# One queue for the prefix's tokens and conditioning weights, scores among the V and G tiles, retention in halves, two semaphores for the S5 matrices

### What does this kernel compute?

```python
mod = (silu(c) @ w_ada + b_ada)[:, None, :]
sh1, sc1, g1, sh2, sc2, g2 = split(mod, 6)
h = rms_norm(x, norm1_w) * (1.0 + sc1) + sh1
q, k, v, g, u = split(h @ w_in, ...)              # 4 heads of 256; u has 1024 columns
q, k = rotary(q), rotary(k)
ret_out = silu(g) * head_group_norm(retention(q, k, v), ret_norm_w)   # scores, decay, state of the prefix
ssm = s5_scan(u, ...)                             # 64 groups of 16 channels, 64 complex states each
ssm_g = gelu(ssm)
ssm_out = ssm_g * sigmoid(ssm_g @ w_glu + b_glu)
x = x + g1 * (concat([ret_out, ssm_out]) @ w_out)
h = rms_norm(x, norm2_w) * (1.0 + sc2) + sh2
gate, up = split(h @ w_gate_up, 2)
return rms_norm(x + g2 * ((silu(gate) * up) @ w_down))
```

### What does the change do?

Tokens of the prefix are issued by GpSimd, in the queue of the weights, in the order x0, x1, A0, x2, x3, A1 and so on, into seven buffers and not three. The S5 matrix blocks start after A2 on TensorE; loads of A5 to U0 stand elsewhere among the C-power blocks. Tokens of the main half wait for A7 and not for U0. `mats` has one semaphore for w1 and one for cl and T, and w1 is fetched after the S products and not after the outputs. Scores are issued two pieces after each of the VG tiles 1 to 6. Retention, group norm and gate come in two halves, after QK tiles 3 and 5. The state copy comes first in its iteration on ScalarE.

```diff
+    t.xs += [m(f"xs{i}", [128, D]) for i in range(3, 7)]
...
-LATE = {2: 6, 5: 7}
+LATE = {1: 7}
...
 def sp_program(nc, d, t, s):
...
-    landed(e, s, "U", 0)
-    e.wait_ge(s.pe_ada, 7)
+    landed(e, s, "A", 7)
     for i in range(8, 16):
         tokens(i)
...
         if cc >= 2:
-            e.wait_ge(s.pe_y, 4 * (cc - 1))
+            e.wait_ge(s.pe_S, 4 * (cc - 1))
...
-        e.dma_start(out=t.w1[i][:], ...).then_inc(s.d_mat[i], 16)
+        e.dma_start(out=t.w1[i][:], ...).then_inc(s.d_w1[i], 16)
+        if cc >= 2:
+            e.wait_ge(s.pe_y, 4 * (cc - 1))
...
 def pool_program(nc, d, t, s):
...
-    load(0)
-    tokens_landed(2)
-    load(1)
-    tokens_landed(5)
-    load(2)
+    for a in range(3):
+        tokens(2 * a); tokens(2 * a + 1)
+        load(a)
...
-    tokens_landed(7)
-    load(3)
+    tokens(6); tokens(7)
+    load(3); load(4)
...
-    for cc in range(5):
-        c_powers(cc)
-        load(4 + cc)
-    c_powers(5); c_powers(6)
-    c_powers(7)
+    c_powers(0); c_powers(1)
+    load(5)
+    c_powers(2); c_powers(3)
+    load(6)
+    c_powers(4)
+    load(7)
+    c_powers(5)
+    load(8)
+    c_powers(6); c_powers(7)
...
 def pe_program(nc, d, t, s):
...
-    for a, tiles, blocks in ((0, (0,), ()), (1, (1, 2, 3), ()), (2, (4, 5), ()), (3, (6, 7), ()), (4, (), ()),
-                             (5, (), (0,)), (6, (), (1, 2)), (7, (), (3, 4))):
-        for i in tiles:
-            normed(i)
+    for a, blocks in enumerate(((), (), (0,), (1,), (2, 3), (4,), (5,), (6,))):
+        if a < 4:
+            normed(2 * a); normed(2 * a + 1)
+        ada(None, a)
         for cc in blocks:
             s5_matrices(cc)
-        ada(None, a)
-    s5_matrices(5)
...
-            e.wait_ge(s.d_mat[cc % 2], 160 * (cc // 2 + 1))
+            e.wait_ge(s.d_w1[cc % 2], 16 * (cc // 2 + 1))
...
+        if k % 4 == 0:
+            e.wait_ge(s.d_ct[cc % 2], 144 * (cc // 2 + 1))
...
-            if j == 3 and h:
-                retention(h - 1)
+            if j in (3, 5) and h:
+                retention(h - 1, (j - 3) // 2)
...
+            if 1 <= j < 7:
+                scores(h, (2 * j - 2, 2 * j - 1))
         for a in ADA_VG[h]:
             ada(r, a)
             r += 1
-        scores(h)
...
 def act_program(nc, d, t, s):
...
+        if (kind, i) in (("KV", 10), ("KV", 26), ("U", 17)):
+            state({10: 0, 17: 1, 26: 2}[i])
         s5_first(r)
...
 def dve_program(nc, d, t, s):
...
+    magnitudes()
     normed(0)
+    turns()
+    normed(1)
     e.wait_ge(s.d_cond, 48)
     ada(0)
-    normed(1); normed(2)
-    magnitudes()
-    normed(3)
+    input_matrices()
+    normed(2); normed(3)
     ada(1)
-    turns()
+    b_powers(0)
...
```

More of the change, by code:

```diff
@@ L131, in place @@
     t.xs.append(m("xs2", [128, D]))
+    m = Map(nc, zone + 32768)
+    t.xs += [m(f"xs{i}", [128, D]) for i in range(3, 7)]
     m = Map(nc, ring + 16384 * (SLOT["A", 8] % 3))
-    t.xm = [m(f"xm{i}", [128, D]) for i in range(2)] + t.xs[2:]
+    t.xm = [m(f"xm{i}", [128, D]) for i in range(2)] + t.xs[2:3]
     m = Map(nc, vb)
@@ L249, in slots @@
         return [nc.alloc_semaphore(f"{name}{i}") for i in range(k)]
-    s.d_ring = slots("d_ring", 3); s.d_xs = slots("d_xs", 3); s.d_st = slots("d_st", 2); s.d_mat = slots("d_mat", 2)
+    s.d_ring = slots("d_ring", 3); s.d_xs = slots("d_xs", 7); s.d_xm = slots("d_xm", 3); s.d_st = slots("d_st", 2); s.d_w1 = slots("d_w1", 2); s.d_ct = slots("d_ct", 2)
     s.d_xres = slots("d_xres", 8); s.d_q = slots("d_q", 1)
@@ L344, with token_sem, tokens_landed @@
 XB = (3, 4, 5)
-LATE = {2: 6, 5: 7}
+LATE = {1: 7}
 def token_tile(t, i):
-    return (t.xs if i < 8 else t.xm)[i % 3]
+    return t.xs[i % 7] if i < 8 else t.xm[i % 3]
+def token_sem(s, i):
+    return s.d_xs[i % 7] if i < 8 else s.d_xm[i % 3]
+def tokens_landed(e, s, i):
+    e.wait_ge(token_sem(s, i), 16 * (i // 7 + 1 if i < 8 else (i - 8) // 3 + 1))
 def normed_out(e, s, j):
@@ L403, in sp_program @@
     e.dma_start(out=t.cT[:], in_=d.cT[:]).then_inc(s.d_c, 16)
[L405 to L414, removed]
     for x, y in ((t.Are, d.A_re), (t.Aim, d.A_im), (t.dtt, d.LS)):
@@ L417, in sp_program @@
     e.dma_start(out=t.E[:], in_=d.E.rearrange("p (a b) -> p a b", b=32)).then_inc(s.d_lam, 16)
-    for i in range(3, 6):
-        tokens(i)
+    for x, y in ((t.n1w, d.n1w), (t.n2w, d.n2w), (t.badaT, d.b_adaT)):
+        e.dma_start(out=x[:], in_=y[:]).then_inc(s.d_cond, 16)
     for x, y in ((t.Bre, d.B_re), (t.Bim, d.B_im), (t.Cre, d.C_re), (t.Cim, d.C_im)):
         e.dma_start(out=x[:], in_=y.rearrange("p (a b) -> p a b", b=16)).then_inc(s.d_s5, 16)
-    tokens(6); tokens(7)
     for x, y in ((t.pmask, d.pmask), (t.tri, d.tri), (t.rnw, d.rnw), (t.bglu, d.bglu), (t.kscale, d.kscale), (t.vdecay, d.vdecay)):
@@ L433, in store, with tokens @@
         e.dma_start(out=d.ks[cc], in_=t.ko[i][:]).then_inc(s.d_st[i], 16)
+    def tokens(i):
+        if i >= 9:
+            e.wait_ge(s.pe_ada, 7)
+        if i >= 11:
+            e.wait_ge(s.n1_xn, i - 2)
+        e.dma_start(out=token_tile(t, i)[:], in_=d.xm[(i - 8) * 128:(i - 7) * 128, :]).then_inc(token_sem(s, i), 16)
     for cc in range(6):
         store(cc)
-    landed(e, s, "U", 0)
-    e.wait_ge(s.pe_ada, 7)
+    landed(e, s, "A", 7)
     for i in range(8, 16):
@@ L447, in mats @@
         if cc >= 2:
-            e.wait_ge(s.pe_y, 4 * (cc - 1))
+            e.wait_ge(s.pe_S, 4 * (cc - 1))
         else:
             e.wait_ge(s.tz, 2)
-        e.dma_start(out=t.w1[i][:], in_=d.w1s[cc].rearrange("p (a r n) -> p a r n", a=4, r=2)).then_inc(s.d_mat[i], 16)
-        e.dma_start(out=t.cl[i][:], in_=d.cls[cc].rearrange("p r (a b) -> p r a b", a=4)).then_inc(s.d_mat[i], 16)
+        e.dma_start(out=t.w1[i][:], in_=d.w1s[cc].rearrange("p (a r n) -> p a r n", a=4, r=2)).then_inc(s.d_w1[i], 16)
+        if cc >= 2:
+            e.wait_ge(s.pe_y, 4 * (cc - 1))
+        e.dma_start(out=t.cl[i][:], in_=d.cls[cc].rearrange("p r (a b) -> p r a b", a=4)).then_inc(s.d_ct[i], 16)
         for k in range(8):
-            e.dma_start(out=t.T[i][16 * k:16 * k + 16, :, 0:(k + 1) * 16], in_=d.ks[cc, :, :, (7 - k) * 16:128]).then_inc(s.d_mat[i], 16)
+            e.dma_start(out=t.T[i][16 * k:16 * k + 16, :, 0:(k + 1) * 16], in_=d.ks[cc, :, :, (7 - k) * 16:128]).then_inc(s.d_ct[i], 16)
     mats(0); mats(1)
@@ L513, in load, with tokens @@
         e.dma_start(out=t.ring[q % 3][:], in_=w).then_inc(s.d_ring[q % 3], 16)
-    def tokens_landed(i):
-        e.wait_ge(s.d_xs[i % 3], 16 * (i // 3 + 1))
+    def tokens(i):
+        if i == 7:
+            e.wait_ge(s.n1_xn, 1)
+        e.dma_start(out=token_tile(t, i)[:], in_=d.xp[i * 128:(i + 1) * 128, :]).then_inc(token_sem(s, i), 16)
     e.dma_start(out=t.identb[:], in_=d.ident[:]).then_inc(s.d_identb, 16)
-    load(0)
-    tokens_landed(2)
-    load(1)
-    tokens_landed(5)
-    load(2)
+    for a in range(3):
+        tokens(2 * a); tokens(2 * a + 1)
+        load(a)
     e.dma_start(out=t.Dd[:], in_=d.Ddiag[:]).then_inc(s.d_Dd, 16)
-    tokens_landed(7)
-    load(3)
+    tokens(6); tokens(7)
+    load(3); load(4)
     e.wait_ge(s.d_s5, 64)
@@ L555, in c_powers @@
         e.tensor_tensor(t.CLb[cc % 2][1][:], x[:], y[:], op=ALU.subtract).then_inc(s.clb, 1)
-    for cc in range(5):
-        c_powers(cc)
-        load(4 + cc)
-    c_powers(5); c_powers(6)
-    c_powers(7)
-    tokens_landed(13)
+    c_powers(0); c_powers(1)
[7 more added lines that the diff above has]
+    c_powers(6); c_powers(7)
+    tokens_landed(e, s, 13)
     load(10)
@@ L644, in rotary, with gate @@
         e.tensor_tensor(dst[:, 1, c], t.rt[3][:], t.rt[1][:], op=ALU.add).then_inc(s.rot_out, 1)
-    def gate(h):
-        for tt in range(8):
+    def gate(h, half):
+        for tt in range(4 * half, 4 * half + 4):
             i = 8 * h + tt
@@ L667, in pool_program @@
         rotary(4 * h); rotary(4 * h + 1)
-        gate(h - 1)
-        rotary(4 * h + 2); rotary(4 * h + 3)
+        gate(h - 1, 0)
+        rotary(4 * h + 2)
+        gate(h - 1, 1)
+        rotary(4 * h + 3)
         while q <= (None, SLOT["VG", 2], SLOT["WO", 0], SLOT["WO", 2])[h]:
@@ L672, in pool_program @@
             q += 1
-    gate(3)
+    gate(3, 0); gate(3, 1)
     load(q)
@@ L930, in score_free, with scores @@
             e.wait_ge(s.sca, 4 * h + p - 7)
-    def scores(h):
+    def scores(h, pieces):
         e.wait_ge(s.rot_out, 8 * h + 8)
-        if h == 0:
+        if h == 0 and pieces[0] == 0:
             e.wait_ge(s.ft, 16)
             e.wait_ge(s.m12, 64)
-        for p, (b, c, width) in enumerate(PIECES):
+        for p in pieces:
+            b, c, width = PIECES[p]
             j = 12 * h + p
@@ L942, in scores, with retention @@
             ins.then_inc(s.pe_sc, 1)
-    def retention(h):
+    def retention(h, half):
         e.wait_ge(s.vg, 16 * h + 16)
         e.wait_ge(s.st, h + 1)
-        for a in range(8):
+        for a in range(4 * half, 4 * half + 4):
             i = 8 * h + a
@@ L1038, in pe_program @@
```

(68 more changed lines are left out.)

### What did one profiled run look like?

How to read it: one execution, slowest core, us unless ns; L and a number is a source line. 1 busy time by engine, 2 the same in 40 slices (tenths; PEclk the granted TensorE clock), 3 DMA queues, 4 the chain that set the end, 5 groups by cost and what they waited for, 6 DMA issues and landing times.

```text
span 2038.4 us, 24529 instructions; the slowest of 8 cores (2016.7 to 2038.4 us)
## 1 busy us (share of the span) xinstructions
PE 1794.1 (88%) x8880; PEld 857.2 (42%) x8880; DVE 678.8 (33%) x1296; ACT 407.7 (20%) x725; POOL 307.4 (15%) x444
## 2 busy tenths in 40 slices
PE   2265798899799998898988999999999999999996
PEld 1132454354343443344554444444443444444442
DVE  1564438507641414132354101113300001332038
ACT  3422525425512210211035000000000000000012
POOL 0336016405530112131000000000000000000000
PEclk8676899899899998998998999999999999999998
DMA  9986574445589757746126644334047443321543
GB/s 216 184 151 166 147 142 89 81 82 97 96 183 168 146 99 130 134 93 192 47 52 102 116 83 76 70 63 93 1 79 139 83 81 67 65 47 26 98 102 147
DMA packets 44534, 215.55 MB, mean 106 GB/s; under 512 B 21488, under 2 KB 21744, under 8 KB 27264
## 3 DMA queue, kind: packets, MB, share of 16 engines
q0 software_dynamic: 14432, 159.46, 45.1%
q1 hardware_dynamic: 29984, 54.52, 7.9%
HBM read 360.56 MB, written 12.85 MB: 183 GB/s over the span
## 4 chain that ended last, share of the span: by engine, by line
PE 70%; DMA 14%; DVE 6%; issue 4%; POOL 3%; ACT 2%; SPq 1%; DVEq 0%; POOLq 0%; ACTq 0%
PE bank L1079 29%; PE bank L1094 14%; PE bank L919 5%; PE bank L1022 5%; PE bank L788 5%; PE bank L911 4%; DMA ring<-w_ada 3%; DMA T<-ks 2%; DMA ring<-w_qk 2%; DMA ring<-w_vg 2%; PE bank L722 2%; DMA wgu<-w_gu 2%; PE bank L982 1%; DVE r_s L1574 1%; DMA xs<-xm 1%
## 5 line engine op out<-in xcount | busy, mean ns | idle before, releaser
L1079 PE MATMUL bank<-h2T,wgu 128*128 128x512 bf16 x2816 | 613.1, 381 | 4.4 <-DMA wgu<-w_gu 4.4
L1079 PEld LDWEIGHTS bank<-h2T,wgu 128*128 128x128 bf16 x2816 | 276.2, 98 | 340.6 <-issue 11.2
L1094 PE MATMUL bank<-wd,act 128*128 128x512 bf16 x1152 | 249.0, 379 | 0.0
L1758 DVE TENSOR_TENSOR act<-bank,sgb 128x512 bf16<-128x512 f32 x88 | 60.9, 692 | 552.4 <-PE bank L1079 552.4
L1352 ACT ACTIVATE sgb<-bank 128x512 bf16<-128x512 f32 x88 | 52.5, 597 | 803.8 <-PE bank L1079 803.8
L1094 PEld LDWEIGHTS bank<-wd,act 128*128 128x128 bf16 x1152 | 112.6, 98 | 136.1
L679 POOL DMA_DIRECT2D wgu<-w_gu x44 | 23.2, 528 | 747.8 <-PE bank L1079 676.7
L1765 DVE TENSOR_TENSOR dt<-bank,g2bc 128x512 f32<-128x512 f32 x96 | 66.4, 691 | 175.8 <-PE bank L1094 173.6
L796 PE MATMUL bank<-ring,hp 128*128 128x512 bf16 x512 | 121.1, 392 | 0.0
L911 PE MATMUL bank<-hm,ring 128*128 128x512 bf16 x512 | 115.5, 387 | 4.1 <-DMA ring<-w_qk 4.1
L919 PE MATMUL bank<-ring,hm 128*128 128x512 bf16 x512 | 112.1, 379 | 2.0 <-DMA ring<-w_vg 2.0
(11 more groups left out here) (208 smaller groups left out, 1808.5 us busy)
## 6 DMA issues: line engine op xcount, KB each, us to landing
ring<-w_ada POOLq DMA_DIRECT2D x24, 2048.0 KB, 18.5
wgu<-w_gu POOLq DMA_DIRECT2D x44, 1024.0 KB, 9.6
wd<-w_dn POOLq DMA_DIRECT2D x8, 2304.0 KB, 17.1
xs<-xp SPq DMA_DIRECT2D x8, 1024.0 KB, 18.9
ring<-w_kv POOLq DMA_DIRECT2D x4, 2048.0 KB, 26.0
ring<-w_qk POOLq DMA_DIRECT2D x4, 2048.0 KB, 23.6
ring<-w_vg POOLq DMA_DIRECT2D x4, 2048.0 KB, 29.9
ring<-w_out POOLq DMA_DIRECT2D x4, 2048.0 KB, 18.2
```

The lines of the kernel that those rows point to most:

```text
L1079: ins = e.matmul(t.b[i % 8][:], t.wgu[f % 3][:, j, kc, :], t.h2T[kc][:, g * 512:(g + 1) * 512], start=(kc == 0), stop=(kc == 15))
L1094: ins = e.matmul(t.b[i % 8][:], t.act[fi][:, tt * 128:(tt + 1) * 128], w[:, fi, :], start=(fi == 0), stop=(fi == n - 1))
L1758: e.tensor_tensor(t.act[q // 2][:, (q % 2) * 512:(q % 2) * 512 + 512], t.b[ffn_index(part, 2 * q + 1) % 8][:], t.sgb[k % 2][:], op=ALU.mul ...
```

### How fast was the old version?

| | before |
|---|---|
| median of 3 runs | 2034.14 us (2033.28 to 2037.14) |
| profiled execution | 2039.49 us, span 2038.4 us on its slowest core |
| spans of the 8 cores | 2016.7 to 2038.4 us |
| TensorE matmul busy | 1794.1 us, 88% of the span |
| VectorE, ScalarE, GpSimd busy | 678.8, 407.7, 307.4 us |
| DMA engines' share, 0 to 60 us | 0.96 |
| DMA engines' share, 60 to 120 us | 0.90 |
| first U tile on TensorE starts at | 183.45 us |
| first QK tile of the third head starts at | 774.89 us |
| from 1100 us to the end: TensorE busy | 915.57 of 938 us |

### Did it help?

The edit hardly moved the run time (-0.35%).

The changed kernel takes 2029.74 us (median of 20 runs), beside 2037.87 us for the kernel before in 20 runs of its own: a ratio of 0.9965, 95% interval 0.9951 to 0.9979, some 7 us less. The forecast was 37 us less.

The account below looks back on a forecast made before the run. Four stretches, each bounded by something else, the prefix by weight transfers in GpSimd's issue order: 20 (prefix) + 15 (S5) + 12 (retention) - 10 (scores) = 37 us less, 1997 us, range 1976 to 2020 us.

Parts of the forecast that it names:

- The prefix (20 us to be won): Prefix: spreading C-power blocks from the third w_ada tile, one fewer among U tiles, recovers idle transfer time: 20 us won.
- The S5 stretch, from the U tiles to the last KV tile (15 us): S5 stretch: waits for T (12.4 us) and state copy (8.0 us) get slack; scan chain stays: 15 of 20 us won.
- Retention in halves (12 us): Heads: two projection tiles of 3.5 us cover each 3.8 us wait for yn: 12 of 15 us won.
- The scores (10 us to be lost): Heads: scores moved ahead expose the next weight load, about 4 us in three heads, some 3 won in the last: 10 lost.

### Why the forecast of 37 us less became 7

The forecast was faster by 37 us, as a sum of four terms. The direction was right, the size wrong, and one term has the wrong sign.

**The prefix (20 us to be won): it lost 27.6 us in the traces, and that is the main cause of the small result.** The forecast took the prefix to be bounded by weight transfers in the order in which GpSimd issues them, looked at the idle DMA time between 120 and 180 us, and put TensorE's waits for normed tokens down as covered by those transfers. This is the step that failed: it put at nothing what becomes of the small transfers that stay in SyncE's queue when all tokens and weights move into GpSimd's and that queue does not empty. 256 KB of S5 constants took 61.6 us from issue to landing, before the change 19.7. VectorE, which now had the S5 input matrices ahead of the third token tile, stood at the constants for 32.9 and 8.8 us and reached that tile at 89.8 us; TensorE's waits for normed tokens grew from 64.5 to 106.5 us, 58.2 of them in one wait; the second w_ada product ran at 94.7 us, the next load waited 65.2 us for it, and the DMA engines that were to be filled fell to a share of 0.66 between 60 and 120 us, where it had been 0.90. With ten constants moved into the large queue, behind the first w_ada tile, and nothing else altered, the kernel took 1997.0 us (0.9826 of before); with the whole prefix put back, 2004.9 us (0.9856). With only VectorE's order altered, so that tokens no longer stood behind the constants, it stayed at 2030 us, since the constants then landed even later: a 16 KB table 87.1 us after issue. So the late constants are the cause, not the order of one engine.

The Trainium skill, "DMA: Bandwidth & Descriptors", section "Queues, rings and completion order", says that each DMA engine takes turns between the queues that have work, a packet at a time. The trace agrees: from 10 to 84 us of the changed kernel, with both queues at work, GpSimd's moved 1,543 packets and SyncE's 1,539. The former held 15.11 MB (9.8 KB a packet), the latter 1.42 MB (0.9 KB a packet), so equal turns left the small transfers under a tenth of the bytes. No run alters the packet sizes, so that part is read from the counts and not tested.

Nor would 20 us have been there without this loss: with the constants in time, the prefix up to the end of the U tiles was 281.8 us, 4.6 less than before in the traces, and by the medians the kernel took 8 us less than with the old prefix put back. What was won lies among the U tiles, where one S5 block fewer stands; ahead of them nothing was won (the first U product came at 192.3 us, before the change at 183.5). The step that failed there is the same one again: the store of an S5 block, 32 KB in SyncE's queue, took 31.1 us beside three queued w_ada loads, and the C-power blocks wait for it ahead of the loads. From 84 to 109 us, while it was under way, GpSimd's queue moved 288 packets (4.19 MB) and SyncE's 287 (0.07 MB).

**The S5 stretch, from the U tiles to the last KV tile (15 us): 21.4 us.** The forecast counted the waits for the matrix T and for the state copy, and both are gone. The stretch went from 282.06 to 260.68 us, and its granted clock from 0.96 to 1.00, which the forecast, made of waits alone, left out. No run puts this part back by itself; the three other traces that have it show 260.6 to 261.0 us.

**Retention in halves (12 us): about twice that.** With the scores alone put back behind the V and G tiles, the heads' stretch is 23.7 us shorter than before, of which the QK stages of the last three heads (from the first QK to the first VG product) make up 20.5 us, 6.6 to 7.4 each, and not the 3.8 us of the wait for the group norm (yn). The rest fits the clock. Behind the wait the last four retention tiles of the first head took 6.4 us at a granted clock of 0.57 in the kernel before, near the lower of the clock's two levels, 1.2 and 2.4 GHz. (Columns: stretch, length, busy us and instructions of TensorE, its weight loads, VectorE, ScalarE and GpSimd, granted clock, DMA share, GB/s.)

```profile
704.70:711.10 6.40, 6.37 (x35) 4.71 (x36) 3.95 (x14) 0.59 (x2) 2.35 (x5) 0.57 0.95 220
```

In the changed kernel the same four, without the wait, took 3.7 us at 1.00:

```profile
719.90:723.60 3.70, 3.70 (x36) 3.31 (x35) 3.02 (x9) 0.29 (x1) 2.10 (x3) 1.00 0.31 126
```

So a wait of 3.8 us and 2.7 us behind it make 6.5 us. No run puts retention back by itself.

**The scores (10 us to be lost): 12.2 us in the heads' stretch.** This was right in mechanism and near in size. The next weight tile is loaded only when the last V and G tile has been read, so matrix work that moves ahead of that tile leaves the load bare: 18.9 us of waits for w_qk and 10.6 for w_glu, before 4.1 and 1.0. By the times of the runs the loss is 4 to 8 us, with overlapping intervals.

The terms as the traces give them: 27.6 - 21.4 - 23.7 + 12.2 - 4.5 = -9.8 us, which is what the two profiled spans differ by (2038.4 and 2028.6); the runs say 7. The last term is the part behind the heads. The fourth of the waits for yn lies there, 3.5 us before, so the forecast's 12 us reach into it; but three other traces that have the change there took 1,087.7 to 1,095.4 us beside the 1,093.0 of before, so those 4.5 us are not clear of the spread. Nor are all of the 27.6: the old prefix took 286.4 us in one trace and 291.3 in another.

### What carries over to other kernels?

When large transfers are gathered into one queue that is kept full, ask for every small transfer left in another queue when it will land and who stands behind it; take its time to landing from a trace with a full queue, not from one where the queue had gaps. What is needed early belongs into the large queue, in order of use. And work that seems to wait may be covering a load: look at what the buffer that it would free is used for next before moving it forward.

### What did the runs show of the hardware that was not expected?

A 32 KB store took 1.9 us at the least, and 31.1 us behind a 256 KB store and beside a full queue; a 16 KB table took 5.7 us to land in the kernel before, 60.9 in the changed one, and 87.1 in the changed one with VectorE's order altered. Moving transfers to another issuing queue did change when they landed: the same 256 KB took 61.6 us in SyncE's queue and 27.5 in GpSimd's. From 10 to 84 us of the changed kernel, with both queues at work, their packets went through in equal numbers (1,543 and 1,539), though one held 9.8 KB a packet and the other 0.9. A wait of TensorE of 3.8 us was followed by 6.4 us at a granted clock of 0.57, where the same work took 3.7 us at 1.00, so that the wait cost 1.7 times its length; behind a 9.4 us wait for w_qk 64 products took 16.82 us at 0.83, where 64 of them took 13.81 at 1.00.
